# Two transformer blocks on one core: bias tables through a shifted row, earlier weight splits, root tables ahead of the sums, and products of constants in TensorE's waits

### Which function is being tuned?

```python
def _swiglu(h, w_in, w_out):
    gt, up = jnp.split(h @ w_in, 2, axis=-1)
    return (jax.nn.silu(gt) * up) @ w_out

def _t5_bias(table, dist):                       # table: 32 buckets x 8 heads
    return table.astype(jnp.float32)[_t5_bucket_2(dist)]

# in first_block, for each of two layers
h = _modulate(x, norm_g[i, 0], mods[:, 0, 0], mods[:, 0, 1])
x = x + MACARON_W * mods[:, 0, 2][:, None, :] * _swiglu(h, ffn_w_in[i, 0], ffn_w_out[i, 0])
...
# in second_block, for each of two layers
y = mixer_ab(...) if layer % 2 == 0 else mixer_c(...)
h = layer_norm(DEEPNORM_ALPHA * h + y, ln_g[layer, 0], ln_b[layer, 0])
y = hier_moe(h, ...)
h = layer_norm(DEEPNORM_ALPHA * h + y, ln_g[layer, 1], ln_b[layer, 1])
```

### Which lines change?

Four things are joined. First, the bias row is stored 128 times over in DRAM, once for each partition, and read with a step of 4095 elements for each partition (a row is 4096 long), so that the shift comes out in the right direction; the product that turned the partitions over is gone, and VectorE adds the mask to the table in place. Second, the first two tiles of ffn1, ffn2 and ffn3 are split at the end of the stage before; in ffn0 both are split after the root. Third, a one-element root on ScalarE stands at the start of each norm. Fourth, `hold(b, n)` makes n products of the 128x128 ones with 256 columns of constants into a bank that nobody reads, at ten places of the code, each ahead of a wait of TensorE.

```diff
+            def hold(b, n):
+                for i in range(n):
+                    mm(bank(b, T), ones, const[:, 0:T], start=True, stop=True)
...
@@ layer_norm_sums
                 sums([sq[:, k, :] for k in range(KT)], each="sq_ready")
+                hold(6, 7)
@@ swiglu, up
+                    if j == 0:
+                        hold(6, 7)
                     pe.wait_ge(S("up_split"), wait_w)
@@ mla
                 norm_sums()
+                hold(6, 14)
...
+                hold(6, 12)
                 line.next("lat_ready")
...
+                hold(6, 27)
                 line.next("qk_ready")
@@ ab
-            def flip_bias(at, landed):
-                pe.wait_ge(S("bias_in"), landed)
-                for b in range(6):
-                    last = mm(bank(b), C("flip"), W(at + b * 512, 512), start=True, stop=True)
-                last.then_inc(S("bias_flipped"), 1)
-                line.next("bias_used")
             def ab():
+                hold(6, 13)
                 pe.wait_ge(S("x_ready"), XR["ab"])
...
-                flip_bias(A_BM, 32)
                 attention("ab")
...
+                hold(6, 16)
                 line.next("lin_fed", 2)
...
+                hold(3, 22)
                 line.next("lin_fed")
@@ moe
+                    hold(7, 5)
                     line.next("pick_ready")
@@ c
-                flip_bias(C_BM, 64)
                 attention("c")
@@ ScalarE
+            def up_high(tag, j):
+                base = SW[tag][1]
+                sem, value = arrived(f"{tag}.{j}")
+                act.wait_ge(sem, value)
+                if base + j >= 2:
+                    act.wait_ge(S("gu_ready"), base + j - 1)
+                fn(w_up[j % 2][0][:, :], piece(f"{tag}.{j}")[:, 0:2048], ACT.Copy).then_inc(S("up_rounded"), 1)
+            def sqrt_table():
+                fn(spare[:, 0:1], C("eps")[:, 0:1], ACT.Sqrt)
             def rms(ph):
+                sqrt_table()
...
-                if ph.startswith("ffn"):
-                    first_up(ph)
                 line.next("ss_ready")
                 fn(STD, bank(7, T), ACT.Sqrt, bias=eps(0), scale=1.0 / D).then_inc(S("std_ready"), 1)
+                if ph == "ffn0":
+                    up_high(ph, 0)
+                    up_high(ph, 1)
@@ swiglu on ScalarE, and likewise up_low on VectorE
+                    if tag in EARLY_UP and j >= n - 1:
+                        up_high(EARLY_UP[tag], j - n + 1)
@@ mla and rwkv, on ScalarE and likewise up_low on VectorE ahead of the residual
+                for j in range(2):
+                    up_high(EARLY_UP["mla"], j)
@@ the bias table
-                    src = bass.AP(tensor=bias_scratch.tensor, offset=P - tok, ap=[[1, P], [512, 8], [1, hi - lo]])
+                    src = bass.AP(tensor=bias_scratch.tensor, offset=255 - tok, ap=[[4095, P], [512, 8], [1, hi - lo]])
-                act.dma_start(bias_scratch[:, :], row).then_inc(S("bias_stored"), 16)
+                act.dma_start(bias_scratch.rearrange("r (h c) -> h r c", h=8),
+                              row.unsqueeze(1).broadcast_to([8, P, 512])).then_inc(S("bias_stored"), 16)
@@ VectorE in ab, ahead of the convolution (in c likewise, in place of the read of PSUM)
+                dve.wait_ge(S("bias_in"), 32)
+                bm = W(A_BM, 8 * ATT).rearrange("p (h c) -> p h c", c=ATT)
+                done(tt_(bm, bm, C("dilated").unsqueeze(1).broadcast_to([P, 8, ATT]), ALU.add))
```

More of the change, by code:

```diff
@@ L111 @@
         FREED[_name] = _n[by_vector(_name)]
-CONST_PLAN = [("ident", P), ("flip", P), ("ones", P), ("rot", 32), ("causal", ATT), ("dilated", ATT),
+CONST_PLAN = [("ident", P), ("ones", P), ("rot", 32), ("causal", ATT), ("dilated", ATT),
               ("strict", P), ("incl", P), ("level", 7 * P), ("hsel", KT * 16), ("hselT", KT * P),
@@ L154, in build @@
         small = sb("small", 512)
+        spare = sb("spare", 8)
         group_order = ctx.enter_context(nc.sbuf_tensor("group_order", [P, 8], mybir.dt.int32))
@@ L342, in build @@
         SW = {"ffn0": (FF_TILES, 0), "ffn1": (FF_TILES, 22), "ffn2": (FF_TILES, 44), "ffn3": (FF_TILES, 66)}
+        EARLY_UP = {"mla": "ffn1", "ffn1": "ffn2", "rwkv": "ffn3"}
         SW_SILU, SW_ADA, ADA_BUFS = 0, SW_LOW + 17408, 4
@@ L1244, in swiglu @@
                 n, base = SW[tag]
[L1246 to L1251, removed]
                 def silu(j, wait_gu, wait_hid):
@@ L1265, in swiglu @@
                 for j in range(n + 1):
-                    if 0 < j < n:
-                        up_high(j, arrived(f"{tag}.{j}")[1], base + j - 1 if base + j >= 2 else None)
+                    if 1 < j < n:
+                        up_high(tag, j)
                     if j >= 1:
@@ L1405, in rwkv @@
                 head_sqrt(1.0 / 64, C("eps", 16)[:, 2:3])
+                for j in range(2):
+                    up_high(EARLY_UP["rwkv"], j)
             BODY["rwkv"] = rwkv
@@ L1657, in residual_gate, with up_low @@
                 done(ts_(gate[:, :], mod(layer, sub, 2), 1.0 if sub == 1 else 0.5, None, ALU.mult))
+            def up_low(tag, j):
+                dve.wait_ge(S("up_rounded"), SW[tag][1] + j + 1)
+                hi, lo = w_up[j % 2]
+                tt_(lo[:, :], piece(f"{tag}.{j}")[:, 0:2048], hi[:, :].bitcast(F32),
+                    ALU.subtract).then_inc(S("up_split"), 1)
             def rms(ph):
@@ L1668, in rms @@
                 if ph.startswith("ffn"):
-                    dve.wait_ge(S("up_rounded"), SW[ph][1] + 1)
-                    tt_(w_up[0][1][:, :], piece(f"{ph}.0")[:, 0:2048], w_up[0][0][:, :].bitcast(F32),
-                        ALU.subtract).then_inc(S("up_split"), 1)
                     line.next("std_ready")
                     done(v.reciprocal(RSTD, STD))
+                    if ph == "ffn0":
+                        up_low(ph, 0)
                     def shifted_low(k):
@@ L1685, in rms @@
                     shifted_low(KT - 1)
+                    if ph == "ffn0":
+                        up_low(ph, 1)
                     return
@@ L1755, in swiglu @@
                 n, base = SW[tag]
[L1757 to L1761, removed]
                 def hidden(j, wait_silu, wait_down):
@@ L1781, in swiglu @@
                 for j in range(n + 1):
-                    if 0 < j < n:
-                        up_low(j, base + j + 1)
+                    if 1 < j < n:
+                        up_low(tag, j)
                     if j >= 1:
@@ L1791, in swiglu @@
                         down_low(j, base + j + 1)
+                    if tag in EARLY_UP and j >= n - 1:
+                        up_low(EARLY_UP[tag], j - n + 1)
                 for j in range(n - 2, n):
@@ L1877, in mla @@
                 attention("mla")
+                for j in range(2):
+                    up_low(EARLY_UP["mla"], j)
                 dve.wait_ge(S("att_out"), 16)
@@ L2026, in rwkv @@
                     done(tt_(y[:, part[b]], y[:, part[b]], hT[:, part[b]], ALU.add), "mix_ready")
+                for j in range(2):
+                    up_low(EARLY_UP["rwkv"], j)
                 residual("rwkv", by_piece("rwkv_out"))
             BODY["rwkv"] = rwkv
-            def bias_banks():
-                return PS[:, 0:6, :].rearrange("p b t -> p (b t)").rearrange("p (h c) -> p h c", c=ATT)
             def ab():
@@ L2057, in ab @@
                 done(tt_(lf, lf, sl[:, :, 4:8], ALU.subtract), "lin_fed")
-                line.next("bias_flipped")
-                done(tt_(W(A_BM, 8 * ATT).rearrange("p (h c) -> p h c", c=ATT), bias_banks(),
-                         C("dilated").unsqueeze(1).broadcast_to([P, 8, ATT]), ALU.add), "bias_used")
                 attention("ab")
@@ L2308, in c @@
                 done(last, "cmpb_ready")
-                line.next("bias_flipped")
-                raw = bias_banks()
+                dve.wait_ge(S("bias_in"), 64)
                 bm = W(C_BM, 8 * ATT).rearrange("p (h c) -> p h c", c=ATT)
@@ L2313, in c @@
                 done(v.memset(W(C_BC, 240), 0.0))
-                v.tensor_copy(bc[:, :, 0, 0:7], raw[:, :, 31:P:16])
-                done(v.tensor_copy(bc[:, :, 1, :], raw[:, :, P + 31:ATT:16]))
+                v.tensor_copy(bc[:, :, 0, 0:7], bm[:, :, 31:P:16])
+                done(v.tensor_copy(bc[:, :, 1, :], bm[:, :, P + 31:ATT:16]))
                 done(tt_(W(C_BC, 240).rearrange("p (h c) -> p h c", h=8), W(C_BC, 240).rearrange("p (h c) -> p h c", h=8),
                          C("cmpmask").unsqueeze(1).broadcast_to([P, 8, 2 * NCMP]), ALU.add))
-                done(tt_(bm, raw, C("causal").unsqueeze(1).broadcast_to([P, 8, ATT]), ALU.add), "bias_used")
+                done(tt_(bm, bm, C("causal").unsqueeze(1).broadcast_to([P, 8, ATT]), ALU.add))
                 dve.wait_ge(S("c_copied"), 6)
@@ L2391, in constants @@
     put("ident", np.eye(P))
-    put("flip", np.eye(P)[::-1])
     put("ones", np.ones((P, P)))
@@ L2527 @@
     out = nc.dram_tensor("out", (P, KT * T), F32, kind="ExternalOutput").ap()
```

(2 more changed lines are left out.)

### Where does the old version spend its time?

The page is one execution under the profiler, slowest core; times in us unless marked ns, Lnnn a source line. Parts: engine busy times, 40 slices in busy tenths (PEclk is TensorE's granted clock), DMA queues, the critical chain, the costliest instruction groups (busy, mean ns, idle before and its releaser), DMA issues.

```text
span 2757.8 us, 35963 instructions
## 1 busy us (share of the span) xinstructions
PE 2525.2 (92%) x15146; PEld 2189.3 (79%) x15146; DVE 1606.2 (58%) x2233; ACT 996.0 (36%) x1224; POOL 81.4 (3%) x116
## 2 busy tenths in 40 slices
PE   3998878998998999998998977999998988999997
PEld 3998647998997869988997746788887846788886
DVE  6886175876877175445552143547994044647995
ACT  2332143334332132223331131436772022436773
POOL 0000000000000004320000000000000000000000
PEclk9999979999998999999999967899999999899999
DMA  7885303774774420004553400647994420646991
GB/s 306 319 317 183 115 23 148 286 269 162 296 283 177 153 77 1 1 1 153 207 191 123 145 2 0 244 183 283 370 356 173 145 76 1 243 184 264 371 370 48
DMA packets 47248, 499.77 MB, mean 181 GB/s; under 512 B 4968, under 2 KB 9448, under 8 KB 9840
## 3 DMA queue, kind: packets, MB, share of 16 engines
q1 hardware_dynamic: 42480, 490.52, 47.0%
q10 hardware_dynamic: 4608, 6.96, 0.8%
HBM read 496.40 MB, written 1.06 MB: 180 GB/s over the span
## 4 chain that ended last, share of the span: by engine, by line
PE 85%; DVE 9%; ACT 2%; DMA 1%; issue 1%; POOL 1%; ACTq 0%; DVEq 0%; POOLq 0%
PE PS L502 26%; PE PS L1052 23%; PE PS L546 13%; PE PS L467 2%; PE PS L893 2%; PE PS L815 2%; PE PS L802 2%; PE PS L811 1%; PE PS L1149 1%; PE PS L485 1%; DMA xT<-x_in 1%; PE PS L634 1%; POOL work L2361 1%; PE PS L599 1%; PE PS L1103 1%
## 5 line engine op out<-in xcount | busy, mean ns | idle before, releaser
L502 PE MATMUL PS<-x_part_hi,w_up_hi 128*128 128x256 f32 x1408 | 407.0, 289 | 31.6 <-DVE x_part_lo L1678 22.6
L502 PE MATMUL PS<-x_part_lo,w_up_hi 128*128 128x256 f32 x1408 | 403.4, 287 | 0.0
L502 PE MATMUL PS<-x_part_hi,w_up_lo 128*128 128x256 f32 x1408 | 403.1, 286 | 0.0
L2166 DVE TENSOR_TENSOR ring_low<-ring,m_w_up 128x2048 fp32r<-128x2048 f32 x128 | 293.0, 2291 | 133.1 <-ACT m_w_up L1485 133.1
L1485 ACT ACTIVATE m_w_up<-ring 128x2048 fp32r<-128x2048 f32 x128 | 245.3, 1916 | 186.1 <-PE PS L1052 186.1
L502 PEld LDWEIGHTS PS<-x_part_hi,w_up_hi 128*128 128x128 f32 x1408 | 275.1, 195 | 34.1 <-issue 24.1
L502 PEld LDWEIGHTS PS<-x_part_lo,w_up_hi 128*128 128x128 f32 x1408 | 275.4, 196 | 0.0
L502 PEld LDWEIGHTS PS<-x_part_hi,w_up_lo 128*128 128x128 f32 x1408 | 275.2, 195 | 0.0
L1052 PE MATMUL PS<-m_w_up,xg_hi 128*128 128x512 f32 x640 | 254.2, 397 | 3.9 <-DVE work L2180 3.9
L1052 PE MATMUL PS<-ring_low,xg_hi 128*128 128x512 f32 x640 | 253.5, 396 | 0.0
L1052 PE MATMUL PS<-m_w_up,xg_lo 128*128 128x512 f32 x640 | 252.6, 395 | 0.0
(11 more groups left out here) (451 smaller groups left out, 4446.3 us busy)
## 6 DMA issues: line engine op xcount, KB each, us to landing
ring<-stream SPq DMA_DIRECT2D x133, 2048.0 KB, 7.8
ring<-stream SPq DMA_DIRECT2D x88, 1536.0 KB, 6.5
work<-stream SPq DMA_DIRECT2D x48, 1024.0 KB, 8.2
hT<-stream SPq DMA_DIRECT2D x16, 1024.0 KB, 7.9
ring<-stream SPq DMA_DIRECT2D x3, 1152.0 KB, 5.5
const<-const_tables ACTq DMA_DIRECT2D x1, 2400.5 KB, 18.7
work<-bias_scratch ACTq DMA_DIRECT2D x2, 1024.0 KB, 10.4
xT<-x_in ACTq DMA_DIRECT2D x1, 1024.0 KB, 25.6
```

The lines of the kernel that those rows point to most:

```text
L502: last = mm(out, w[a][:, lo:lo + P], x[b][:, at:at + T], start=start and i == 0, stop=stop and i == 2, skip_group_check=skip)
L2166: tt_(ring_low[n][:, part], ring[n][:, part], m_w_up[g % 3][:, :].bitcast(F32), ALU.subtract).then_inc(S("up_split"), 1)
```

### How fast was the old version?

| what | value |
|---|---|
| median of three runs | 2767.78 us |
| the profiled execution's own time | 2759.62 us |
| its span | 2757.8 us |
| TensorE matmul busy | 2525.2 us (92%) |
| VectorE busy | 1606.2 us (58%) |
| ScalarE busy | 996.0 us (36%) |
| TensorE's share of the chain that ended last | 85% |
| VectorE's share of it | 9% |
| mean granted TensorE clock | 0.95 |
| DMA | 499.77 MB, 181 GB/s |

### What was predicted before the run?

TensorE was taken to bound the kernel, at 92% of the span, with waits at stage seams. Terms of 16, 19, 10 and 2 us summed to 47 us less, so 2721 us, range 2697 to 2745 us.

### Faster or slower?

The edit saved 2.3% of the run time.

The changed kernel takes 2704.14 us (median of four runs, 2703.26 to 2705.99) against 2767.82 us (median of four): 63.7 us less, a ratio of 0.9772 with a 95% interval of 0.9755 to 0.9789. The forecast was 2721 us, 47 us less, with a range of 2697 to 2745 us.

What follows compares the result with a forecast made beforehand.

Steps and rivals of the forecast that it cites:

- The bias path: Before two attentions: no partition-turning product or wait for VectorE's mask; 6 us in the first, 10 in the second, 16 together.
- The early splits: Feed-forward starts: splitting both weight tiles a stage earlier saves 7 us at three starts, less 3 us back; sum 19 us.
- The very first start: First of the four feed-forward starts: it keeps its order and gives 1 us.
- The early root tables: Start of each norm: ScalarE's root table loads lie mostly under the sums, so loading early gives 2 us.
- The products of constants: TensorE's waits: 182 products bring the clock back, 1.5 to 3 us for about eight seams, less overruns; 10 us.
- The way to slower: TensorE's waits: products at the low clock take 158 us, not 79, overrun by some 60 us; 2781 us, chance slower 0.03.
- 37 us for the rest: All but the products in TensorE's waits: 16 us before attentions, 19 us at feed-forwards, 2 us for root tables.

### Why was the prediction right, and which term was too small?

The time fell from 2767.8 to 2704.1 us, ratio 0.9772 (0.9755 to 0.9789). Faster was forecast, by 47 us where it was 64 us. The main cause is the products of constants: with all 182 left out, and the rest of the change kept, the kernel took 2735.5 us, so they bring 31 to 34 us, half of the gain. What they bring is the granted clock of TensorE's work behind its waits (0.949 on average without them, 0.975 with them).

**What bounds the kernel.** It was said that TensorE bounds it and that the change acts on the seams between stages, so that what is removed there reaches the end. That held. The matmul share rose from 92% to 95% of the span.

**The bias path: 16 us forecast, 20 to 26 us by the timed runs, 17.9 us by the traces.** The forecast gave the second attention (stage c) the whole of 10 us and the first (stage ab) only 6 us, since ScalarE would still have table loads and a Silu to do. With the product that turns the partitions over put back alone, the kernel took 2724.1 us, the c stage was 10.6 us longer and the ab stage 7.3 us. After the change four loads of 1.28 us and a Silu of 1.91 us stand on the chain there, as forecast. The larger store stayed under the projections: the mask is added to the table at 1533.9 us, and the attention's gates come at 1576 us. The Trainium skill ("ScalarE: Activation LUTs", What ACT_TABLE_LOAD costs) gives about 1283 ns for a load, and the trace agrees with 1.28 us. The drain of about 1380 ns that it adds to each switch is not seen in these four: each load starts 0.02 us behind the function before it, and the next function 0.02 us behind the load.

**The early splits: 19 us forecast, 16 to 19 us measured.** With the splits put back to where they were, and all else kept, the kernel took 2720.0 us. The forecast had 7 us for each of three starts and 3 us of cost ahead of the residual at the end of ffn1; by the traces the stage of ffn1 gave 5.1 us with that cost in it, ffn2 5.8 us and ffn3 7.5 us. The cost is on the chain after, as a copy of 1.91 us and 1.41 us of a subtraction. The very first start was to give 1 us and gave nothing. A cost at the end of mla, where splits stand ahead of a residual too, was not forecast: that stage was 3.9 us shorter with them put back, though chance may have made most of that.

**The early root tables: 2 us forecast, 2 to 5 us measured,** with an interval that does not part it from nothing. That is the kernel without the early roots, at 2706.2 us. It agrees with the forecast that the loads lie mostly under the sums.

**The products of constants: 10 us forecast, 31 to 34 us measured. This is the term that was mis-sized.** The mechanism was named rightly: they bring the clock back in idle time. The size was wrong in two ways. First, it was priced as 1.5 to 3 us for about eight seams, as if a seam cost one short stretch at the low clock. But where short products and new waits follow each other, the clock stays low almost right through. Without the products the granted clock was 0.50 over 19 us of the routing ahead of the first experts (1707 to 1726 us). In the mLSTM part, behind the first attention, nearly every short group ran at about half speed: eight turns took 1.97 us against 1.09 us, eight products 3.78 us against 2.05 us. From those turns to the end of the stage it took 58.5 us without the products of constants and 49.9 us with them. By the traces, 25 of the 34 us lie in three stages, ab and the two experts. Keeping only the 89 products of ab, the layer norms and the experts gave 2711.8 us, so the 93 of the first block bring 8 to 10 us. Second, overruns of 1 to 2 us were subtracted where a wait begins at the low clock. Of the 17 places where the products run in the trace, 13 are wholly at the full clock: 16 products took 7.07 us in a wait of 8.4 us, and 22 took 9.74 us in one of 10.9 us. At the two routings the five products ran wholly at half speed, 4.61 us in a wait of 3.47 us, and delayed the work behind by less than 1 us. Only ahead of the attention of mla did they overrun clearly, 13.96 us in 12.21 us. That attention was no faster for it: 42.60 us at a granted clock of 0.86, 42.86 us at 0.92. The likely reason, not tried, is that more than half of its chain is work of VectorE and ScalarE and time between engines. The whole stage of mla, which got 53 of the products, took 183.4 us with them, and 186.7 and 183.3 us in the two kernels without them, so what they bring there is not known.

**That the waits have to be filled to their end** was shown by halving each count. The kernel took 2730.4 us; half of the work kept 5 to 6 us of the 31 to 34 us. The low clock after a half-filled wait was shorter than after an empty one, 17 us against 24 us at the first routing, but it was still there. The Trainium skill ("TensorE: Matmul & The Clock Gate", Part 1: The HAM clock gate) says that the rate depends on how busy the engine has been recently, at 1.2 or 2.4 GHz; the two levels and the halved speed behind an idle stretch agree with this trace. It puts the ramp, in its account of the warm-up, at under 1% of a typical kernel's span. Here the clock falls again behind many waits, and the products alone bring 1.1% to 1.2% of 2765 us.

**The way to slower** (the products run at the low clock, take 158 us and overrun by 60 us) did not happen. In the trace 13 of the 17 places ran at the full clock, and by the rows the overruns of the other four come to about 3 us in all.

**The parts do not add up.** Left out one at a time they cost 69 us by the medians and 84 us by the ratios, and together they bring 64 us. These two sums are no better known than their terms. Clearer is that without the products the rest brings 28.7 us (2764.25 to 2735.52), where 37 us were forecast for it and its parts, left out one by one, come to 38 to 50 us. The forecast was thus nearer in its total than in its parts, and that was luck: 10 us for the products was 21 to 24 us too low, and 37 us for the rest was, without the products, 8 us too high.

**Left open.** The rwkv stage was 2.7 us longer after than before, and 4.3 us longer with the products left out. It was 2.6 to 4.4 us longer in each kernel that lacks one part, so none of the four parts alone is the reason. Of the 2.7 us, 1.9 us lie in one group of eight products near its end, behind the same wait of 2.40 us: 7.19 us after, 5.31 us before, with the granted clock at 0.50 from 1224.2 to 1234.4 us after. Why the clock fell there earlier is open. ffn0 was 1.6 us longer, without a known cause. Where exactly the parts overlap was not tried.

### What carries over to other kernels?

When an engine with a clock that follows its use waits often, price its low clock by the stretch and not by the seam: add up the time of all work that the rows show at half speed, up to the next full-speed row, and take half of that as the most that filling the waits can bring. Fill a wait up to its end, since filling the first half of each brought a sixth of the gain here, and expect little ahead of work whose chain passes through the other engines, as before the attention of mla. When a serial step is taken out between two engines, look for the third engine's queue behind it, here four table loads, since that is what the time falls to.

### What did the runs show of the hardware?

- Filling two waits of 8.4 and 10.9 us with products of constants took the granted clock of the last part of ab to 1.00, where it had been 0.73 over 63 us with the waits empty (1640.00 to 1703.35 us before, 1619.00 to 1674.30 us after).
- Behind a wait that was left half empty the clock fell too, and it fell late. After 2.64 us of idle time the routing's first group of four products still took 1.04 us, and the groups from 2.7 us on took 1.88 and 1.73 us; after 0.92 us of idle time the same groups took 1.05 and 1.06 us.
- With all waits filled the clock still fell within the routing: it was 0.50 from 1695.2 to 1702.0 us, 7.9 us after the routing began, with idle stretches of 0.92 us ahead of it and 1.49 us in it.
- An Exp followed by a Ln loaded two tables, 1.28 us each, on top of one for the Silu and one for the next Exp.
